# Attention's long prompt units: four heads' probabilities scaled together by key columns, with two signals a unit

**Trace summary.** How to read it: one execution, slowest core, us unless ns; L and a number is a source line. 1 busy time by engine, 2 the same in 40 slices (tenths; PEclk the granted TensorE clock), 3 DMA queues, 4 the chain that set the end, 5 groups by cost and what they waited for, 6 DMA issues and landing times.

```text
span 1867.4 us, 28303 instructions
## 1 busy us (share of the span) xinstructions
PE 1700.4 (91%) x10413; PEld 1453.9 (78%) x10413; DVE 1377.0 (74%) x2173; ACT 961.8 (52%) x1290; POOL 80.2 (4%) x87
## 2 busy tenths in 40 slices
PE   4998888999999999969998889679999999999990
PEld 4986455989999999969974559468888888888880
DVE  7797666486555555687986674578888889888886
ACT  4336665243212212132356562258888888888882
POOL 0000000000000000000000000430000000000002
PEclk8999896999999999989998878879999999999995
DMA  3740011212222222116401111469999999999974
GB/s 156 209 151 24 23 68 46 69 57 91 85 77 77 92 80 90 35 46 189 141 38 39 68 46 41 180 243 369 372 380 382 378 379 381 377 377 376 378 304 163
DMA packets 73445, 330.37 MB, mean 177 GB/s; under 512 B 16130, under 2 KB 29122, under 8 KB 55618
## 3 DMA queue, kind: packets, MB, share of 16 engines
q1 hardware_dynamic: 64674, 301.60, 43.6%
q0 software_dynamic: 6800, 23.38, 3.7%
q10 hardware_dynamic: 1872, 4.06, 0.6%
HBM read 310.23 MB, written 22.85 MB: 178 GB/s over the span
## 4 chain that ended last, share of the span: by engine, by line
PE 77%; DVE 15%; ACT 3%; issue 3%; POOL 1%; DMA 1%; DVEq 0%; ACTq 0%; SPq 0%; POOLq 0%
PE ps L2005 20%; PE ps L1664 18%; PE ps L1921 14%; PE ps L2026 10%; DVE x L1129 4%; PE ps L1809 2%; PE ps L1829 2%; PE ps L1779 2%; PE ps L1687 1%; ACT parena L840 1%; DVE w_middle L1065 1%; PE ps L1900 1%; PE ps L2011 1%; PE ps L1630 1%; PE ps L1791 1%
## 5 line engine op out<-in xcount | busy, mean ns | idle before, releaser
L829 ACT ACTIVATE w_high<-w 128x1024 fp32r<-128x1024 f32 x82 | 87.0, 1061 | 346.2 <-PE ps L1664 166.8
L2005 PE MATMUL ps<-mixed_high,hidden_low 128*128 128x512 f32 x576 | 190.1, 401 | 5.8 <-DVE hidden_low L1536 5.8
L2005 PE MATMUL ps<-h_high,hidden_low 128*128 128x512 f32 (+1 forms) x576 | 161.1, 358 | 0.0
L956 ACT ACTIVATE mixed_high<-w 128x2048 fp32r<-128x2048 f32 x74 | 139.2, 1913 | 4.9 <-DMA w<-in_moe_gu 2.4
L1921 PE MATMUL ps<-h_low,w_high 128*128 128x288 f32 (+1 forms) x656 | 141.6, 297 | 0.0
L2005 PEld LDWEIGHTS ps<-mixed_high,hidden_low 128*128 128x128 f32 x576 | 109.4, 190 | 32.1 <-issue 6.0
L1664 PE MATMUL ps<-hidden_low,w_high 128*128 128x288 f32 x608 | 131.2, 297 | 0.0
L1129 DVE SCALAR_TENSOR_TENSOR x<-uext,par,x 128x512 f32<-128x512 f32 x240 | 124.4, 519 | 8.5
L956 ACT ACTIVATE h_high<-w 128x2048 fp32r<-128x2048 f32 (+1 forms) x72 | 113.4, 1623 | 29.1 <-DMA w<-in_moe_gu 28.6
L840 ACT ACTIVATE parena<-ps 128x512 f32<-128x512 f32 (+4 forms) x136 | 69.8, 513 | 105.7 <-PE ps L1809 34.6
L1921 PE MATMUL ps<-h_high,w_low 128*128 128x288 f32 (+1 forms) x574 | 123.7, 297 | 0.0
(11 more groups left out here) (393 smaller groups left out, 4022.9 us busy)
## 6 DMA issues: line engine op xcount, KB each, us to landing
w<-in_moe_gu SPq DMA_DIRECT2D x61, 2048.0 KB, 8.2
carena<-in_moe_dn SPq DMA_DIRECT2D x48, 1024.0 KB, 7.2
w<-in_split_w SPq DMA_DIRECT2D x82, 512.0 KB, 3.5
w<-in_w_in SPq DMA_DIRECT2D x32, 512.0 KB, 4.3
bias<-in_moe_dn SPq DMA_DIRECT2D x12, 1024.0 KB, 8.8
w<-in_moe_gu_last SPq DMA_DIRECT2D x12, 1024.0 KB, 7.8
parena<-sorted_rows POOLq DMA_DIRECT2D x12, 512.0 KB, 9.2
bias<-in_moe_dn SPq DMA_DIRECT2D x12, 512.0 KB, 10.4
```

The source lines that it names most:

```text
L829: done(nc.scalar.activation(piece_parts[p % 4][0], piece_raw[p % 4], ACT.Copy), w_high)
L956: nc.scalar.activation(up_high[c % 2][:, half], WR[k_ % 3][:, half], ACT.Copy).then_inc(up_high_ready, 1)
L2005: last = M(PS[:, 2 + c % 2, 0:n], x_[:, k, :], w[:, k, :], start=(k == j == 0), stop=(k == KD - 1 and j == 2))
```

**Old kernel.**

| what | value |
|---|---|
| median of 3 runs | 1873.82 us (1870.64 to 1874.11) |
| the profiled execution's own time | 1868.99 us, span 1867.4 us |
| TensorE busy over the span | 1700.4 us, 91% |
| VectorE busy over the span | 1377.0 us, 74% |
| ScalarE busy over the span | 961.8 us, 52% |
| second layer's attention, 979 to 1127 us: TensorE, VectorE, ScalarE busy | 124.54, 99.38, 91.87 us of 148 |
| granted TensorE clock there | 0.82 |

**Task.**

```python
p = masked_softmax(s.reshape(B, q_block, N_KV, GROUP, nk), ok.reshape(B, q_block, N_KV, 1, nk))
o_slc = jnp.einsum('bthgn,bthnd->bthgd', p.astype(qb.dtype), g[..., 1, :].reshape(B, q_block, N_KV, nk, HEAD_DIM))
...
p = masked_softmax(s, wok[None, :, None, None, :])
o_swa = jnp.einsum('bthgs,bshd->bthgd', p.astype(qb.dtype), wkv[:, :, 1])
...
o_att = (gate[..., 0:1] * o_cmp + gate[..., 1:2] * o_slc + gate[..., 2:3] * o_swa).reshape(B, T, D_ATT)
```

**Modification.** A unit is "long" if it is a prompt unit with three or four blocks of keys (i 2 or 3), 8 of the 24 units of a layer. For these VectorE scales all four heads at once in two operations: the first 256 key columns before the next unit's first maximum, the other 128 or 256 columns after its second maximum. Each operation has a signal; TensorE waits for the first before the unit's first transpose and for the second before the transpose of key block 2. The scores that stand between a long unit's tiles are shared out by rounding down instead of up. ScalarE copies all of a long unit's tiles but the last before it waits for the maxima whose exponentials it takes in the same step.

```diff
--- before.py
+++ after.py
@@ -405,7 +405,14 @@
         def tiles_through(u):
             return sum(n_tiles(v) for v in range(u + 1))
 
+        def long(u):
+            return units[u][0] == "prompt" and units[u][1] >= 2
+
+        def ready_through(u):
+            return sum(2 if long(v) else 1 for v in range(u + 1))
+
         S_L = sum(n_scores(u) for u in range(U_L))
+        R_L = ready_through(U_L - 1)
         T_L = tiles_through(U_L - 1)
         block = ctx.enter_context(nc.Block())
 
@@ -877,13 +884,17 @@
                 done(nc.scalar.activation(SM[:, 60:61], SM[:, 41:42], ACT.Exp))
                 for u in range(U_L + 3):
                     copies = n_tiles(u - 3) if u >= 3 else 0
-                    heads = 0
+                    heads = early = 0
+                    if u >= 3 and long(u - 3):
+                        early = copies - 1
+                        for j in range(early):
+                            copy_tile(u - 3, j)
                     if 1 <= u <= U_L:
                         act.wait_ge(p_max, l * U_L + u)
                         heads = GRP if units[u - 1][0] == "prompt" else 1
-                    for j in range(max(copies, heads)):
-                        if j < copies:
-                            copy_tile(u - 3, j)
+                    for j in range(max(copies - early, heads)):
+                        if j < copies - early:
+                            copy_tile(u - 3, early + j)
                         if u == 2 and j % 2 == 0:
                             pointwise(j // 2)
                         if j < heads:
@@ -1267,6 +1278,11 @@
                     else:
                         factors(GRP, 1, gs[:, i, 2:3], total(s, GRP))
 
+                def weigh_long(u, half):
+                    n = slice(0, 2 * P) if half == 0 else slice(2 * P, (units[u][1] + 1) * P)
+                    p_ = pr[u % 4][:, :, n]
+                    done(V.tensor_tensor(p_, p_, rc[:, GRP:2 * GRP].unsqueeze(2).to_broadcast([P, GRP, n.stop - n.start]), ALU.mult), p_ready)
+
                 def weigh(u, j):
                     kind, i, g, w = units[u]
                     s = u % 4
@@ -1315,8 +1331,10 @@
                         to_max = GRP if units[u][0] == "prompt" else 1
                     if 2 <= u < U_L + 2:
                         sums(u - 2)
-                        to_weigh = GRP if units[u - 2][0] == "prompt" else 1
+                        to_weigh = 0 if long(u - 2) else GRP if units[u - 2][0] == "prompt" else 1
                     for j in range(GRP):
+                        if 2 <= u < U_L + 2 and long(u - 2) and j % 2 == 0:
+                            weigh_long(u - 2, j // 2)
                         if j < to_max:
                             head_max(u, j)
                         if j < to_weigh:
@@ -1847,7 +1865,7 @@
                         pointwise()
                         pe.wait_ge(z_free["act"], freed(f"pw1.{l}"))
                     if v >= 0:
-                        pe.wait_ge(p_ready, l * U_L + v + 1)
+                        pe.wait_ge(p_ready, l * R_L + ready_through(v) - long(v))
                         o = l * O_L + v // 2
                         if v % 2 == 0 and v >= 4:
                             pe.wait_ge(o_out, o - 1)
@@ -1856,11 +1874,13 @@
                         turn(v, parts[0])
                         for at, part in enumerate(parts):
                             n = tile[0] - 1
-                            until = -(-to_score * (at + 1) // len(parts))
+                            until = to_score * (at + 1) // len(parts) if long(v) else -(-to_score * (at + 1) // len(parts))
                             for e in range(scored, until):
                                 scores(u, e)
                             scored = until
                             if at + 1 < len(parts):
+                                if parts[at + 1] == 2:
+                                    pe.wait_ge(p_ready, l * R_L + ready_through(v))
                                 turn(v, parts[at + 1])
                             add_values(v, part, n, o)
                     for e in range(scored, to_score):
```

**After the run.** About level: a run takes 0.46% more time than it did.

With the change the kernel took 1880.80 us in the median of 7 runs (1877.38 to 1885.39), beside 1873.12 us for the kernel before (7 runs): a ratio of 1.0046, 95% interval 1.0033 to 1.0059. It is slower by 7.7 us where 1854 us was forecast. The profiled execution after has a span of 1881.2 us, near its median; the one before (1867.4 us) was faster than its median, so the two traces lie 13.8 us apart and not 7.7.

What follows compares the result with a forecast made beforehand. A loop was taken as the bound: TensorE awaits VectorE's last head scaling, which alternates with the next unit's maxima. Waiting 6.0 plus clock 6.4 us a layer, 25 us for two layers, less a fifth, gave 1854 us, range 1843 to 1869.

Steps and rivals of the forecast that it cites:

- TensorE is released sooner: Attention's long units: TensorE starts after one wide scaling, released some 3.4 and 2.6 us sooner, 6.0 us a layer less waiting.
- the first of them the third: Second layer: the forecast placed the waits of 3.96 and 3.38 us before the third and fourth long prompt pair.
- The wide operation costs about 1.23 us: VectorE's scaling on 128x1024 was estimated at 1.23 us, from the nearest row of that size, a subtraction.
- the 2.7 us forecast: VectorE's added work from the wide scalings in attention: some 2.7 us a layer, mostly off TensorE's path.
- the clock stays up: TensorE's matmuls after the long waits: with waits under 1 us the clock mostly stays up, saving 6.4 us a layer.
- the 9.4 and 6.3 us of slow work: Second layer: TensorE's low-clock work after the two long waits, four transposes taking 1.11 us instead of 0.66.
- a fifth of the gain: Deduction from the 25 us: later scores and exponentials behind the copies bring some waits and low clock back elsewhere.
- The other side: Rival: VectorE's loop, not its order, sets the pace; 2.7 us a layer and later work show, about 1880 us; slower 0.09.
- that sentence: The rival's wording: VectorE's 2.7 us a layer and the later scores, maxima and exponentials show in full, about 1880 us.
- the 25 us that were added up: Attention of two similar layers: waiting and clock gains together 12.4 us a layer, 25 us, all on TensorE's path.

**Why the prediction was wrong.**

The main cause of the slowdown is the rounding down of the scores between a long unit's tiles. With only that undone the kernel took 1864.1 us instead of 1880.8, 0.5% faster than before (ratio 0.9936 to 0.9967). With the two wide scalings and their two signals alone, ScalarE's order and the rounding as before, it took 1859.4 us (ratio 0.9914 to 0.9940).

1. *TensorE is released sooner; the long waits for scaled probabilities go.* Right. The waits of 3.96 and 3.38 us in the second layer fell to none and 0.75 us, all such waits there from 13.0 to 6.7 us, close to the 6.0 us a layer that were forecast. The two long waits stood before the second and the fourth of the four long pairs; the forecast calls the first of them the third.

2. *The wide operation costs about 1.23 us.* Right: 1.22 to 1.23 us for 128x1024, and VectorE is busy 102.0 instead of 99.2 us in a layer's attention, the 2.7 us forecast. The Trainium skill (VectorE: DVE Perf Modes, section The perf-mode tier table) puts an fp32 operation on two tensors at half the rate of one with a scalar; the trace agrees in direction: 2.45 us for 2048 elements in two operations, against 1.94 us in four with a scalar.

3. *With the waits under 1 us the clock stays up, worth 6.4 us a layer.* This is the step that failed. The same matmuls of the two attention stages took 262.2 us instead of 248.4, and the granted clock went from between 0.82 and 0.84 down to between 0.79 and 0.80. The second long pair no longer waited for its release, yet its first unit ran at a granted clock of 0.61, as it had at 0.60 before. (That stretch and the one after the other long wait were the 9.4 and 6.3 us of slow work in the forecast; the rows show the low clock for some 8 us in the second one.) New idle times of 1.5 to 2.5 us had come elsewhere in the loop: waits of 1.5 us or longer in the two stages went from 6 to 12, with 6 again when the scores were rounded up again. For ScalarE's copies TensorE waited 9.4 us in the second layer, before 3.8, and after an idle time of 2.08 us its rows show the low clock for some 6 us. Even with the scalings alone the clock gave only 4.2 us of the 12.8 forecast for two layers: the long waits were gone, but one of 1.73 us for a copy had come in the step of the second long pair, whose granted clock was 0.74. The Trainium skill (TensorE: Matmul & The Clock Gate, section A second HAM failure mode: psum-queue depth-cycling) tells of a kernel whose frequent short idle times between groups of matmuls made the clock swing between its two levels and cost throughput; this trace agrees, with less idle time in all (43.2 against 46.4 us) and 13.8 us more busy time. An idle time of that length did not always lower the clock: with the scores rounded up again one of 2.58 us was followed by four transposes in 0.66 us.

4. *Later scores and exponentials behind the copies cost a fifth of the gain, some 5 us.* This term was mis-sized. The rounding costs 16.7 us with ScalarE's early copies and 22.6 us without them (1882.0 against 1859.4 us); ScalarE's order costs some 4.7 us where the scores are rounded up, which is not clear of noise. The prediction saw a delay of scores and not that scores are filler: TensorE transposes a tile and multiplies it only after ScalarE has copied it, and the scores in that first gap are work for the meantime. Rounding down leaves the first gap empty in the steps of seven of the eight long units. With one score step put back there, and rounding down kept, 9.5 of the 16.7 us came back (1871.3 us). With the first gaps emptied and the later scores as with rounding up the kernel took 1894.1 us and waited 14.9 us for copies in the second layer. The remaining 7.2 us belong to the later scores. That they act through VectorE, which gets to them later, fits two waits: one for VectorE to empty a bank of scores is 1.50 us with later scores and 1.07 without, and the one for the scaled probabilities of the first short pair is 2.25 us with them, 0.91 with rounding up. What these waits cost was not separated.

5. *The other side: VectorE's loop sets the pace, 1880 us.* The time was met, but by luck and another way. With all of VectorE's added work and none of the rounding the kernel was 13.3 us faster. The later scores that stood in that sentence counted, but by the first gap that they left empty about as much as by their lateness.

Of the 25 us that were added up, the scalings and signals alone bring 13.3 us. In their trace attention is 12.7 us shorter, 8.5 us of it waiting and 4.2 us the clock: waiting forecast at 12.0 for two layers, the clock at 12.8.

The parts are not additive, and that is not settled: emptying the first gaps (1894.1 us) is dearer than rounding down everywhere (1880.8 us). That kernel empties one more first gap and puts some scores into the second gap in pairs; in its trace attention has 49.5 us idle and 264.1 us busy, against 43.2 and 262.2, so most of what it has more is waiting. Which idle times lower the clock differs from kernel to kernel in these traces; what each idle time cost by that was not separated, so the path from rounding through waits to the clock is read from traces, while the cost of the rounding is shown by runs.

**What to carry to other kernels.**

Work that TensorE does between a transpose and the product that needs its copy is filler that has a worth: before moving it, look at what the engine does in that gap without it. When a change removes a long wait, count the clock's gain only where every wait of the same loop was followed through; here the clock lost more than the waits gave. A change of three parts is worth taking apart: one part alone gave 0.7%, and another took more than that back.

**What the runs showed of the hardware that was not expected.**

TensorE's busy time for the same matmuls in the two attention stages ran from 235.3 us (the change with the scores rounded up again, its fastest execution, granted clock 0.88 to 0.89) to 285.8 us (rounding down alone in the kernel before, 0.74 to 0.75). Idle time went from 37.9 to 68.2 us over the kernels and did not order them: the kernel with 43.2 us idle was slower than the one before it with 46.4. In the second layer of the whole change waits of 2.08, 1.50, 2.45 and 1.63 us were each followed by matmuls at the low clock, at once or within some 2 us; one of 2.25 us in the same stage was not, nor were ones of 2.58 and 1.50 us with the scores rounded up again. In the kernel before, the low clock also came after waits of only 0.82 and 0.53 us.
